# One level of Strassen's algorithm in the feed-forward products of a hybrid decoder step, in two token halves

## The chip, the cores and the metric

The kernel runs on one core of a Trainium2 chip. The metric is the device time of one execution in microseconds (us), the median of several runs. The engines are named as the profile names them: PE is TensorE (matmuls), PEld its weight loads, DVE is VectorE, ACT is ScalarE, POOL is GpSimd, and SP only issues DMAs here. SBUF is the on-chip memory, PSUM the memory that matmuls write.

## The reference

One layer of a decoder runs for 1024 prompt tokens and 8 sample tokens with the same weights. The change touches its last two lines, the output projection of the cross attention and the feed-forward part.

```python
x = x + token_mix(rms_norm(x, norm_mix_g))            # convolution group and gated linear attention
x = x + cross_attn(rms_norm(x, norm_xa_g), mk, mv)    # its last product is  o @ w_xo, 1024 x 1024
h = rms_norm(x, norm_ffn_g)
x = x + jnp.square(jax.nn.relu(h @ w_up)) @ w_down    # w_up 1024 x 4096, w_down 4096 x 1024
y = rms_norm(x, final_g)
```

## The kernel before

Everything is kept with features on the 128 partitions and tokens along the row: `x_res` is 8 blocks of 128 features by T = 1032 tokens (8 sample tokens and 1024 prompt tokens). All weights come as numbered tiles of 1024 inputs by 128 outputs (512 KB). Each tile is one product: 8 blocks of inputs (k), three matmuls each for every one of three token blocks of 344 columns, 72 matmuls in all (`tile_product`, L1305).

Three matmuls, since each fp32 factor is split into a high part (the value rounded to fp32r) and a low part (the value minus the high part); high by high, high by low and low by high are summed in PSUM. So every operand needs a copy, done on ACT, and a subtraction. For a weight tile, ACT makes the high part in one instruction (`w_high`, L765) and POOL the low part in two instructions of 128x512 (`lo`, L676):

```python
gp.tensor_tensor(split(t, slot)[:, 1, part, :], src,
                 split(t, slot)[:, 0, part, :].bitcast(F32), ALU.subtract).then_inc(w_low_done, 1)
```

The order on each engine is written out by hand, with semaphores between the engines; each engine works strictly through its own list. The raw weight tile lies in one of two slots that SP fills (`load_w`), the split tile in one of two, and the result in one of two sets of three PSUM banks.

The last 72 tiles are: 8 of the output projection `w_xo` (from `T_XO`), each followed on DVE by the residual sum and the sum of squares (`residual_tile`, L2195 and L2204), with the operand of the feed-forward made on the way (L1116 on ACT, L1910 on DVE); then 64 of the feed-forward (from `T_FF`), in 4 groups of 8 tiles up and 8 tiles down. After an up tile DVE takes max(.., 0) times the norm's factor out of PSUM (L2374), ACT squares it and copies the high part (L1236, L1239), and DVE subtracts the low part (L2379). After a down tile DVE adds PSUM to `x_res` (L2384). The last two down tiles are computed together by token blocks of 392, 384 and 256 columns (L1845), so that the final norm and the stores of `y` can start early.

## Time and profile before

| what | value |
|---|---|
| median of 3 runs | 1443.41 us (1442.57 to 1444.26) |
| span of the profiled execution | 1441.1 us |
| PE busy | 1424.3 us, 99% of the span |
| DVE, ACT, POOL busy | 571.1, 473.2, 414.3 us |
| feed-forward, first matmul to the end of the span | 704.55 to 1441.1 us |
| granted TensorE clock, mean | 0.999 of full speed |

The span runs from the first to the last instruction. An engine's busy time leaves out its waits. The median of the runs is 2.3 us above the span of the profiled execution, so a sum made on the trace gets 2.3 us added to be compared with a median.

### The profile page before, as it was taken

Reading aid. Unit: us, or ns where it says so; the run is one execution under the profiler, and the core shown is the slowest. Engines: PE = TensorE matmul, PEld = TensorE weight load, DVE = VectorE, ACT = ScalarE, POOL = GpSimd, SP = SyncE. Lnnn points to the kernel's source line nnn. Section 1 sums busy time; section 2 is a strip of 40 time slices with the busy share of each in tenths; the row PEclk is TensorE's granted clock in tenths of the full one; section 3 lists DMA queues with packets and bytes.
Section 4 is the critical chain, followed back from the end, with each engine's and each line's share of the span. In section 5 each row is a group of like instructions: output and inputs, shape, how many; then the busy total and the mean of one; then the engine's idle time right before and its main releaser. Section 6 shows DMA issues by size and latency. Waiting matters only on the chain.

```text
span 1441.1 us, 22538 instructions
## 1 busy us (share of the span) xinstructions
PE 1424.3 (99%) x9509; PEld 1395.9 (97%) x9509; DVE 571.1 (40%) x644; ACT 473.2 (33%) x634; POOL 414.3 (29%) x324
## 2 busy tenths in 40 slices
PE   7999999999999999999999999999999999999997
PEld 7999999997999999899999999999999999999997
DVE  5639998885533655523322111221112211122124
ACT  7662354457524343312332101321003210032224
POOL 6545492227122211012222222222222222222220
PEclk9999999999999999999999999999999999999999
DMA  8511250112524211861111111111111111111113
GB/s 341 168 52 54 57 53 30 42 33 67 228 92 166 98 45 45 285 228 45 44 45 44 59 44 44 44 44 59 44 44 44 44 58 44 44 44 44 45 43 118
DMA packets 47455, 114.12 MB, mean 79 GB/s; under 512 B 7768, under 2 KB 23448, under 8 KB 45984
## 3 DMA queue, kind: packets, MB, share of 16 engines
q1 hardware_dynamic: 47392, 113.22, 24.8%
q8 instruction: 48, 0.79, 0.2%
q14 instruction: 15, 0.12, 0.0%
HBM read 100.90 MB, written 12.30 MB: 79 GB/s over the span
## 4 chain that ended last, share of the span: by engine, by line
PE 96%; ACT 2%; DVE 1%; issue 0%; DMA 0%; SPq 0%; DVEq 0%; ACTq 0%
PE ps L1305 60%; PE ps L1418 16%; PE ps L1712 6%; PE ps L1435 3%; PE m L1386 2%; PE ps L1746 1%; PE ps L1665 1%; PE m L1625 1%; PE ps L1845 1%; PE ps L1725 1%; PE m L1689 1%; PE m L1638 1%; PE ps L1656 0%; PE m L1540 0%; DVE x_res L2432 0%
## 5 line engine op out<-in xcount | busy, mean ns | idle before, releaser
L676 POOL TENSOR_TENSOR w_split<-w_raw,w_split 128x512 fp32r<-128x512 f32 x230 | 313.8, 1385 | 964.8 <-ACT w_split L765 964.7
L1305 PE MATMUL ps<-a_op,w_split 128*128 128x344 f32 x3168 | 499.4, 319 | 0.0
L1305 PEld LDWEIGHTS ps<-a_op,w_split 128*128 128x128 f32 x3168 | 497.8, 188 | 0.5 <-issue 0.5
L1305 PE MATMUL ps<-b_op,w_split 128*128 128x344 f32 x2304 | 362.3, 319 | 0.0
L1305 PEld LDWEIGHTS ps<-b_op,w_split 128*128 128x128 f32 x2304 | 361.7, 188 | 0.0
L1418 PE MATMUL ps<-a_op,w_split 128*128 128x344 f32 x1440 | 232.8, 321 | 0.0
L1418 PEld LDWEIGHTS ps<-a_op,w_split 128*128 128x128 f32 x1440 | 226.6, 188 | 0.4
L765 ACT ACTIVATE w_split<-w_raw 128x1024 fp32r<-128x1024 f32 x116 | 121.7, 1050 | 261.8 <-PE ps L1305 246.0
L2010 DVE SCALAR_TENSOR_TENSOR ps<-conv_in,par,ps 128x1024 f32<-128x1024 f32 x103 | 133.0, 1291 | 3.3
L2374 DVE SCALAR_TENSOR_TENSOR tmp<-ps,rstd 128x1032 f32<-128x1032 f32 x32 | 39.5, 1233 | 211.0 <-PE ps L1305 203.2
L2384 DVE TENSOR_TENSOR x_res<-x_res,ps 128x1032 f32 x24 | 29.5, 1230 | 230.8 <-PE ps L1305 230.8
L1236 ACT ACTIVATE tmp<-tmp 128x1032 f32<-128x1032 f32 x32 | 34.1, 1066 | 259.1 <-DVE tmp L2374 259.1
L1712 PE MATMUL ps<-b_op,w_split 128*128 128x344 f32 x504 | 83.0, 321 | 0.0
L1712 PEld LDWEIGHTS ps<-b_op,w_split 128*128 128x128 f32 x504 | 79.7, 188 | 0.4
L2195 DVE TENSOR_TENSOR x_res<-x_res,ps 128x1032 f32<-128x1032 f32 x22 | 27.0, 1228 | 129.2 <-PE ps L1305 124.8
L2379 DVE TENSOR_TENSOR a_op<-tmp,a_op 128x1032 f32 x32 | 39.5, 1234 | 80.7 <-ACT a_op L1239 80.7
L1116 ACT ACTIVATE b_op<-x_res,par 128x1032 fp32r<-128x1032 f32 x16 | 18.6, 1160 | 101.9 <-DVE x_res L2195 101.9
L1239 ACT ACTIVATE a_op<-tmp 128x1032 f32 x32 | 34.2, 1067 | 4.3
L1435 PE MATMUL ps<-m_op,w_split 128*128 128x256 f32 x192 | 26.8, 302 | 7.7 <-DVE m_op L1910 7.7
L1435 PEld LDWEIGHTS ps<-m_op,w_split 128*128 128x128 f32 x192 | 25.9, 209 | 7.9 <-issue 7.7
L810 ACT ACTIVATE tmp<-x_res 128x1032 f32<-128x1032 f32 x19 | 20.1, 1056 | 33.1 <-DVE x_res L2195 33.0
L1910 DVE SCALAR_TENSOR_TENSOR b_op<-x_res,par,b_op 128x1032 fp32r<-128x1032 f32 x16 | 22.8, 1422 | 19.7 <-ACT b_op L1116 19.7
(266 smaller groups left out, 1122.3 us busy)
## 6 DMA issues: line engine op xcount, KB each, us to landing
w_raw<-in_wt SPq DMA_DIRECT2D x117, 512.0 KB, 3.5
cache_b<-in_cache_v SPq DMA_DIRECT2D x8, 1024.0 KB, 11.9
x_in<-in_x SPq DMA_DIRECT2D x4, 1032.0 KB, 9.2
x_spill<-x_res SPq DMA_DIRECT2D x8, 516.0 KB, 2.6
w_more<-in_wt SPq DMA_DIRECT2D x8, 512.0 KB, 6.1
cache_a<-in_cache_k SPq DMA_DIRECT2D x2, 2048.0 KB, 10.9
cache_b<-in_cache_k SPq DMA_DIRECT2D x2, 2048.0 KB, 11.9
x_res<-in_x SPq DMA_DIRECT2D x1, 3096.0 KB, 11.1
```

What stands on the lines that cost most here:

```text
L676: gp.tensor_tensor(split(t, slot)[:, 1, part, :], src, split(t, slot)[:, 0, part, :].bitcast(F32), ALU.subtract).then_inc(w_low_done, 1)
L765: act.activation(split(t, slot)[:, 0, :, :], src, ACT.Copy).then_inc(w_high_done, 1)
L1236: act.activation(tmp[:, j, :], tmp[:, j, :], ACT.Square).then_inc(scalar_step, 1)
L1239: act.activation(dst, tmp[:, j, :], ACT.Copy).then_inc(hidden_high, 1)
L1305: last = pe.matmul(ps[:, c0 // CB, 0:w], w_split[:, slot, wp, k, :], src[:, k, xp, c0:c0 + w], start=(k == 0 and j == 0), stop=(k == KT - ...
L1418: last = pe.matmul(PS[0][:, b, 0:CB], w_split[:, p % 2, wp, k, :], a_op[:, k, xp, b * CB:(b + 1) * CB], start=(k == 0 and j == 0), stop=(k ...
L1435: last = pe.matmul(bank, w_[:, wp, k, :], m_op[:, k, xp, :], start=(n % 2 == 0 and k == 0 and j == 0), stop=(n % 2 == 1 and k == KT - 1 an ...
L1712: last = pe.matmul(PS[0][:, b, 0:CB], w_split[:, t % 2, wp, k, :], b_op[:, k, xp, b * CB:(b + 1) * CB], start=(k == 0 and j == 0), stop=(k ...
L2010: link(dve.scalar_tensor_tensor(out=conv_acc, in0=src, scalar=t_, in1=conv_acc, op0=ALU.mult, op1=ALU.add))
L2374: dve.scalar_tensor_tensor(out=cols(tmp[:, j, :]), in0=pcols(bank_of(T_FF + j)), scalar=0.0, in1=cols(rstd[:, :]), op0=ALU.max, op1=ALU.mu ...
L2379: dve.tensor_tensor(dst, tmp[:, j, :], hi, ALU.subtract).then_inc(hidden_low, 1)
L2384: dve.tensor_tensor(x, x, pcols(bank_of(T_FF + j)), ALU.add).then_inc(ps_free, 1)
```

## The change

The tokens are cut into two halves of HT = 516 columns, and each half into two quarters of Q = 258. The feed-forward is done for the first half, all 8 groups of it, and then for the second. One step takes two weight tiles (output blocks p and p+4) and one token half. It views the weights as 2 x 2 blocks (inputs 0-511 and 512-1023 by the two output blocks, A11, A12, A21, A22) and the activations as 2 x 2 blocks (the two halves of the inputs by the two token quarters), and computes the product by Winograd's form of Strassen's algorithm: 7 block products in place of 8. A block product is 4 blocks of inputs by three matmuls of 258 columns, 12 matmuls, so a step has 84. There are 64 steps; the last is done by the plain product, in blocks of 258, 172 and 86 columns.

The weight factors of a step are A11, A12, A22 and four sums S1 to S4; POOL makes the sums, ACT the high parts, DVE five of the low parts and POOL two. They lie in a ring of 8 slots. The activation factors are B11, B12, B21, B22 and four sums T1 to T4, seven of them used (`u_op` for the up products, `d_op` for the down products); DVE makes the sums and the low parts. The seven products are added up by DVE out of PSUM into four quarter results. All weight tiles are loaded once for each half. The norm's factor is applied to the activations ahead of the up product now. Six of the eight output-projection tiles are done in two halves too, so that the first half can start earlier.

```diff
+STEPS = [(half, g, kind, p) for half in range(2) for g in range(FG) for kind in ("up", "down") for p in range(KT // 2)]
+N_ST = len(STEPS)
+LAST_STEP = N_ST - 1
+NTH = [sum(STEPS[r][2] == STEPS[s][2] for r in range(s)) for s in range(N_ST)]
+GROUP = [s // KT for s in range(N_ST)]
+SWITCH = N_ST // 2 - KT // 2
+SUM_STEPS = range(N_ST // 2 + 4, N_ST // 2 + 8)
+NORM_STEP = N_ST // 2 + 13
+SCALE_STEPS = (47, 52, 53, 54)
+COMBOS = ("A11", "S2", "S1", "S3", "A12", "S4", "A22")
+LAST_COMBOS = ("A11", "A12", "A21", "A22")
+HIGH_ORDER = ("A11", "S2", "A12", "S1", "S3", "A22", "S4")
+DVE_LOWS = ("A11", "S2", "S1", "S3", "S4")
+POOL_LOWS = ("A12", "A22")
+FACTOR = (B11, T2, T1, T3, B21, B22, T4)
+BANK = (0, 1, 2, 3, 0, 2, 3)
...
+            def load_pair(s):
+                for i, t in enumerate(step_tiles(s)):
+                    if s == 0:
+                        sp.wait_ge(w_low_done, 2 * (T_SPLIT - 1 + i))
+                    elif s == 1:
+                        sp.wait_ge(squares_summed, 19)
+                    else:
+                        sp.wait_ge(comb_sums, 4 * (s - 1))
+                        sp.wait_ge(comb_high, 7 * (s - 1))
+                        sp.wait_ge(comb_low_dve, len(DVE_LOWS) * (s - 1))
+                        sp.wait_ge(comb_low_pool, len(POOL_LOWS) * (s - 1))
+                    r = (2 * s + i) % 4
+                    sp.dma_start(ff_raw[r], WT[t]).then_inc(w_loaded[RAW_LOADED[r]], 16)
...
+            for s in range(N_ST):
+                if s == LAST_STEP:
+                    for name in POOL_LOWS:
+                        comb_low(s, name)
+                    continue
+                s1, s3, s4 = (comb_raw(comb_of(s, name)) for name in ("S1", "S3", "S4"))
+                wait_raw(gp, s, "A21")
+                wait_comb_free(gp, comb_of(s, "S1"))
+                comb_sum(s1, raw_part(s, "A21"), raw_part(s, "A22"), ALU.add)
+                wait_raw(gp, s, "A11")
+                gp.wait_ge(comb_sums, 4 * s + 1)
+                if s >= 1:
+                    wait_comb_low(gp, s - 1, "S2")
+                comb_sum(s2_raw[:, :, :], s1, raw_part(s, "A11"), ALU.subtract)
+                wait_comb_free(gp, comb_of(s, "S3"))
+                comb_sum(s3, raw_part(s, "A11"), raw_part(s, "A21"), ALU.subtract)
+                comb_low(s, "A12")
+                wait_comb_free(gp, comb_of(s, "S4"))
+                gp.wait_ge(comb_sums, 4 * s + 2)
+                comb_sum(s4, raw_part(s, "A12"), s2_raw[:, :, :], ALU.subtract)
+                comb_low(s, "A22")
...
+            def comb_top(s, name):
+                if s == LAST_STEP and name not in LAST_COMBOS:
+                    return
+                c = comb(comb_of(s, name))
+                wait_comb_free(act, comb_of(s, name))
+                if name[0] == "A":
+                    wait_raw(act, s, name)
+                else:
+                    act.wait_ge(comb_sums, 4 * s + int(name[1]))
+                act.activation(c[:, 0], comb_low_from(s, name), ACT.Copy).then_inc(comb_high, 1)
...
+            def factors(half, k):
+                lo_ = u_f32[:, k, 1, :, :]
+                r = halves2(rstd[:, half_cols(half)])
+                dve.wait_ge(rstd_ready, 4 + half)
+                for m, dst in ((k, lo_[:, B11:B12 + 1, :]), (k + 4, lo_[:, B21:B22 + 1:B22 - B21, :])):
+                    link(dve.scalar_tensor_tensor(out=dst, in0=halves2(x_res[:, m, half_cols(half)]),
+                                                  scalar=par[:, G_FF + m:G_FF + m + 1], in1=r, op0=ALU.mult, op1=ALU.mult))
+                link(dve.tensor_tensor(lo_[:, T1:T3 + 1, :], lo_[:, B12:B22 + 1, :], lo_[:, B11:B12 + 1, :], ALU.subtract))
+                link(dve.tensor_tensor(lo_[:, T2, :], lo_[:, B22, :], lo_[:, T1, :], ALU.subtract))
...
+            def add_first(s):
+                dve.wait_ge(product_done, 7 * s + 2)
+                dve.wait_ge(p1_read, s + 1)
+                dve.tensor_tensor(u2, p1[:, :], bank(s, 1), ALU.add).then_inc(c_step, 1)
...
+            for s in range(LAST_STEP):
+                kind, p = STEPS[s][2:]
+                after_up = s >= 1 and STEPS[s - 1][2] == "up"
+                if s >= 1:
+                    add_c21(s - 1)
+                    if not after_up:
+                        x_rest(s - 1)
+                if after_up and p == 0:
+                    hidden_sums(s - 1)
+                comb_low(s, "S4")
+                if after_up and p == 0:
+                    hidden_low(s - 1, "sums")
+                    hidden_last_sum(s - 1)
+                    hidden_low(s - 1, "rest")
+                elif after_up:
+                    hidden_sums(s - 1)
+                    hidden_last_sum(s - 1)
+                if s == SWITCH + KT // 2:
+                    factor_rest(1, 3)
+                add_first(s)
+                comb_low(s + 1, "A11")
+                add_second(s)
+                if after_up and p:
+                    hidden_low(s - 1, "all")
+                if s in SUM_STEPS and s > SUM_STEPS[0]:
+                    final_add(2 * (s - SUM_STEPS[0]))
+                if s - 1 >= LAST_STEP - 3:
+                    end_add(STEPS[s - 1][3])
+                add_c22(s)
+                comb_low(s + 1, "S2")
+                comb_low(s + 1, "S1")
+                if s == LAST_STEP - 1:
+                    comb_low(s + 1, "A21")
+                if SWITCH < s < SWITCH + KT // 2:
+                    factor_rest(1, s - SWITCH - 1)
+                if kind == "down":
+                    x_first(s)
+                add_c12(s)
+                if kind == "down":
+                    x_second(s)
+                elif p == 3:
+                    hidden_low(s, "first")
+                comb_low(s + 1, "S3")
+                if s in SUM_STEPS:
+                    final_add(2 * (s - SUM_STEPS[0]) + 1)
+                if s in SCALE_STEPS:
+                    final_scale(2 * SCALE_STEPS.index(s))
+                    final_scale(2 * SCALE_STEPS.index(s) + 1)
+                if SWITCH <= s < SWITCH + KT // 2:
+                    factors(1, s - SWITCH)
+            add_c21(LAST_STEP - 1)
...
+            def bank_free(s, i):
+                if s == 0 and i == 0:
+                    pe.wait_ge(ps_free, T_SPLIT - 1)
+                if s == 0 and i == 1:
+                    pe.wait_ge(sums_read, 9)
+                if s == 1 and i in (0, 2):
+                    pe.wait_ge(sums_read, 11)
+                if s == NORM_STEP + 1 and i in (0, 2):
+                    pe.wait_ge(sums_read, 13)
+                if s >= 2 and i == 0:
+                    wait_c11_read(pe, s - 2)
+                if s >= 2 and i in (1, 2, 3):
+                    pe.wait_ge(c_step, 5 * (s - 2) + (1, 4, 5)[i - 1])
+                if i >= 4:
+                    pe.wait_ge(c_step, 5 * s + i - 3)
...
+            def product(s, i, ks=range(KT // 2)):
+                op = u_op if STEPS[s][2] == "up" else d_op
+                if ks[0] == 0:
+                    wait_comb_low(pe, s, COMBOS[i])
+                    bank_free(s, i)
+                weights = comb(comb_of(s, COMBOS[i]))
+                for k in ks:
+                    factor_wait(s, i, k)
+                    for j, (wp, xp) in enumerate(((0, 0), (0, 1), (1, 0))):
+                        last = pe.matmul(SETS[s % 2][BANK[i]][:, 0:Q], weights[:, wp, k, :], op[:, k, xp, FACTOR[i], :],
+                                         start=(i < 4 and k == 0 and j == 0),
+                                         stop=(k == KT // 2 - 1 and j == 2), skip_group_check=(i >= 4))
+                if ks[-1] == KT // 2 - 1:
+                    last.then_inc(product_done, 1)
```

What the engines' lists hold now is shown at three places. The first is DVE's list in the up phase of the kernel before, from one loop's body, two tiles:

```order
L2374 SCALAR_TENSOR_TENSOR tmp<-ps,rstd 128x1032 [waits tile_done]
L2376 ISA
L2379 ISA [waits hidden_high]
L2379 TENSOR_TENSOR a_op<-tmp,a_op 128x1032
L2373 REGISTER_ALU
L2374 SCALAR_TENSOR_TENSOR tmp<-ps,rstd 128x1032 [waits tile_done]
L2376 REGISTER_ALU
L2379 ISA [waits hidden_high]
L2379 REGISTER_ALU
L2379 TENSOR_TENSOR a_op<-tmp,a_op 128x1032
```

It is 2 working instructions for each tile of 72 matmuls. Below is one step of 84 matmuls after an up step (the added L2865 to L2880 make the sums of the hidden activations, L2890 their low parts, L2807 the weights' low parts, L2815 to L2836 add up products out of PSUM); L2836 and one more L2807 close the step. Of these L2815, L2823, L2828, L2832 and L2836 read PSUM and one SBUF tensor, the others two SBUF tensors:

```order
L2865 TENSOR_TENSOR d_f_115<-d_f_115 128x516 [waits hid_square]
L2874 TENSOR_TENSOR d_f_115<-d_f_115 128x258 [waits vector_step]
L2880 TENSOR_TENSOR d_f_115<-d_f_115 128x258 [waits hid_raw,hid_square]
L2815 TENSOR_TENSOR spare<-p_123,m 128x258 [waits p1_read,product_done]
L2807 TENSOR_TENSOR comb_a<-w_raw,comb_a 128x512 [waits comb_high]
L2823 TENSOR_TENSOR d_f_115<-spare,ps 128x258 [waits c_step,product_done]
L2890 TENSOR_TENSOR d_op<-d_f_115,d_op 128x1806 [waits hid_high]
L2828 TENSOR_TENSOR d_f_115<-d_f_115,ps 128x258 [waits c_step,product_done]
L2807 TENSOR_TENSOR comb_a<-s_raw,comb_a 128x512 [waits comb_high]
L2807 TENSOR_TENSOR comb_b<-comb_b_120,comb_b 128x512 [waits comb_sums,comb_high]
L2832 TENSOR_TENSOR d_f_115<-spare,ps 128x258 [waits product_done]
L2807 TENSOR_TENSOR comb_b<-comb_b_120,comb_b 128x512 [waits comb_high]
```

It is 14 working instructions now, 9 of which read two SBUF tensors. The second place is the same engine in a down step that follows a down step; here L2845 to L2855 add to `x_res`, and one L2836 closes the step:

```order
L2855 TENSOR_TENSOR x_res<-x_res,spare 128x516 [waits c_step]
L2807 TENSOR_TENSOR comb_b<-comb_b_120,comb_b 128x512 [waits comb_high]
L2815 TENSOR_TENSOR spare<-p_123,m 128x258 [waits p1_read,product_done]
L2807 TENSOR_TENSOR comb_a<-w_raw,comb_a 128x512 [waits comb_high]
L2823 TENSOR_TENSOR spare<-spare,ps 128x258 [waits c_step,product_done]
L2828 TENSOR_TENSOR spare<-spare,ps 128x258 [waits c_step,product_done]
L2807 TENSOR_TENSOR comb_a<-s_raw,comb_a 128x512 [waits comb_high]
L2807 TENSOR_TENSOR comb_a<-comb_a_119,comb_a 128x512 [waits comb_sums,comb_high]
L2845 TENSOR_TENSOR x_res<-x_res,ps 128x258 [waits product_done]
L2832 TENSOR_TENSOR spare<-spare,ps 128x258 [waits product_done]
L2850 TENSOR_TENSOR x_res<-x_res,spare 128x258 [waits c_step]
L2807 TENSOR_TENSOR comb_a<-comb_a_119,comb_a 128x512 [waits comb_high]
```

In the kernel before a down tile has the one instruction L2384 there; now a step has 13, 7 of which read two SBUF tensors (L2845 reads PSUM). The third place is POOL's list. Before, in the feed-forward loop (two tiles, the last rows are the loop's own):

```order
L676 TENSOR_TENSOR w_split<-w_raw,w_split 128x512 [waits w_high_done]
L676 TENSOR_TENSOR w_split<-w_raw,w_split 128x512
L672 REGISTER_ALU
L676 TENSOR_TENSOR w_split<-w_raw,w_split 128x512 [waits w_high_done]
L676 TENSOR_TENSOR w_split<-w_raw,w_split 128x512
L735 REGISTER_ALU
L735 COMPARE_AND_BRANCH
```

And now, one step (L914 are the sums S1, S2, S3 and S4, L919 the low parts of A12 and A22):

```order
L914 TENSOR_TENSOR comb_a_119<-w_raw 128x512 [waits product_done,w_loaded0]
L914 TENSOR_TENSOR s_raw<-comb_a_119,w_raw 128x512 [waits comb_low_dve,comb_sums,w_loaded1]
L914 TENSOR_TENSOR comb_a_119<-w_raw 128x512 [waits product_done]
L919 TENSOR_TENSOR comb_a<-w_raw,comb_a 128x512 [waits comb_high]
L914 TENSOR_TENSOR comb_a_119<-w_raw,s_raw 128x512 [waits comb_sums,product_done]
L919 TENSOR_TENSOR comb_a<-w_raw,comb_a 128x512 [waits comb_high]
```

POOL's instructions keep their shape of 128x512, each with two SBUF inputs; there are 2 for each tile of 72 matmuls before, and 6 for each step of 84 now.

## Rows read from the trace of the kernel before

**Rows 1.** The page: the chain that ended last, by engine and by line

```profile
PE 96%; ACT 2%; DVE 1%; issue 0%; DMA 0%; SPq 0%; DVEq 0%; ACTq 0%
PE ps L1305 60%; PE ps L1418 16%; PE ps L1712 6%; PE ps L1435 3%; PE m L1386 2%; PE ps L1746 1%; PE ps L1665 1%; PE m L1625 1%; PE ps L1845 1%; PE ps L1725 1%; PE m L1689 1%; PE m L1638 1%; PE ps L1656 0%; PE m L1540 0%; DVE x_res L2432 0%
```

**Rows 2.** Windows: busy us of each engine, with counts; feed-forward, then end

```profile
704.55:1406.75 702.20, 701.88 (x4472) 701.59 (x4471) 125.55 (x101) 148.73 (x145) 167.58 (x124) 1.00 0.15 46
1406.75:1441.10 34.35, 27.02 (x172) 25.98 (x170) 17.95 (x27) 15.33 (x23) 3.55 (x2) 0.94 0.35 124
```

**Rows 3.** Waits, 745 to 1400 us: us in total, times, longest us

```profile
POOL w_split L676 <- ACT w_split L765: 506.3, 59, 12.2
DVE x_res L2384 <- PE ps L1305: 230.8, 24, 10.1
```

**Rows 4.** Timeline of PE: start us, us, instruction, count

```profile
796.46 90.61 PE L1305 MATMUL ps<-a_op,w_split 128*128 128x344 f32 x576
886.91 90.53 PE L1305 MATMUL ps<-b_op,w_split 128*128 128x344 f32 x576
...
477.57 2.98 PE L1625 MATMUL m<-k_op,a_op 128*128 128x256 f32 x24
480.39 3.94 PE L1712 MATMUL ps<-b_op,w_split 128*128 128x344 f32 x24
...
211.66 1.95 PE L1386 MATMUL m<-acc,k_t 128*128 128x128 f32 x16
213.36 4.03 PE L1418 MATMUL ps<-a_op,w_split 128*128 128x344 f32 x24
```

**Rows 5.** Groups of DVE and ACT by shape: busy us, mean ns of one

```profile
L2379 DVE TENSOR_TENSOR a_op<-tmp,a_op 128x1032 f32 x32 | 39.5, 1234 | 80.7 <-ACT a_op L1239 80.7
L2258 DVE TENSOR_TENSOR a_op<-ps,a_op 128x512 fp32r<-128x512 f32 x16 | 10.7, 688 | 8.0 <-ACT a_op L1176 8.0
L2407 DVE TENSOR_TENSOR x_res<-x_res,ps 128x256 f32<-128x256 f32 x2 | 0.8, 420 | 0.8 <-PE ps L1845 0.8
L1239 ACT ACTIVATE a_op<-tmp 128x1032 f32 x32 | 34.2, 1067 | 4.3
L1142 ACT ACTIVATE v_op<-v_raw 128x512 fp32r<-128x512 f32 x4 | 2.5, 620 | 0.0
L917 ACT ACTIVATE conv_in<-ps 128x344 f32<-128x344 f32 x12 | 5.5, 458 | 34.4 <-PE ps L1418 34.3
```

**Rows 6.** Timeline, DVE instructions that follow one another without a wait

```profile
303.39 0.69 DVE L2040 TENSOR_TENSOR q_t<-q_t,tmp 128x512 f32<-128x512 f32 x1
303.99 0.73 DVE L2066 COPY_PREDICATED sc_t<-mask,m 128x512 f32<-128x512 int8 x1
```

**Rows 7.** Timeline, DVE reading PSUM and one SBUF tensor beside POOL

```profile
171.78 2.56 POOL L676 TENSOR_TENSOR w_split<-w_raw,w_split 128x512 fp32r<-128x512 f32 x2 [7.14 <-ACT w_split L765]
171.98 6.59 DVE L2010 SCALAR_TENSOR_TENSOR ps<-conv_in,par,ps 128x1024 f32<-128x1024 f32 x5
```

**Rows 8.** Timeline of DVE and POOL around 316 us

```profile
314.89 1.23 DVE L2109 TENSOR_TENSOR rstd<-rstd,tmp 128x1032 f32<-128x1032 f32 x1
315.03 4.47 POOL L676 TENSOR_TENSOR w_split<-w_raw,w_split 128x512 fp32r<-128x512 f32 x2 [13.92 <-ACT w_split L765]
316.23 2.13 DVE L2109 TENSOR_TENSOR rstd<-rstd,conv_in 128x1032 f32<-128x1032 f32 x1
318.28 1.76 DVE L2040 TENSOR_TENSOR q_t<-q_t,tmp 128x512 f32<-128x512 f32 x1
```

**Rows 9.** The same in the feed-forward, after an up tile

```profile
732.70 1.23 DVE L2379 TENSOR_TENSOR a_op<-tmp,a_op 128x1032 f32 x1 [2.57 <-ACT a_op L1239]
733.46 2.86 POOL L676 TENSOR_TENSOR w_split<-w_raw,w_split 128x512 fp32r<-128x512 f32 x2 [5.09 <-ACT w_split L765]
```

**Rows 10.** Timeline: the last matmuls, and the end

```profile
1429.79 2.71 PE L1845 MATMUL ps<-a_op,w_split 128*128 128x256 f32 x21
1435.50 2.48 DVE L2432 TENSOR_TENSOR x_res<-x_res,ps 128x512 f32<-128x512 f32 x4 [0.80 <-PE ps L1861]
```

740 lines of the change are left out of this document (544 added, 196 removed).

## The prediction

> **What bounds the kernel now.** I read the chain of work that ended last first: PE holds 96% of it, and the matmuls of `tile_product` alone 60% [rows 1]. Then the windows: in the feed-forward PE is busy for all of its 702.2 us at full clock (the 1.00 in the row), while DVE has 125.6, ACT 148.7 and POOL 167.6 us of work there [rows 2]. The waits say the same from the other side: POOL stood 506 us for ACT, and DVE 231 us for PE in the down tiles alone [rows 3]; nobody keeps PE waiting. So what counts is the time of a tile on PE: 8 tiles of 72 matmuls start 90.45 us after one another's group, 11.31 us a tile and 157.0 ns for 344 columns [rows 4]. Two tiles, an up and a down, take 22.62 us.
>
> **PE's part.** 24 matmuls of 256 columns take 2.82 us, 117.5 ns each [rows 4]; with the slope to 344 columns (39.5 ns for 88) 258 columns cost 118.4 ns. A step of 84 is 9.95 us, where the tile it stands for took 11.31: PE alone would gain 1.36 us a step, 86 us over 63 steps. The rule for the gap of back-to-back matmuls (the Trainium skill, "TensorE: Matmul & The Clock Gate", section "Back-to-back issue gap") gives 110.0 ns for 258 columns, an estimate, and 9.24 us a step. For 256 columns it gives 109.2 ns against the row's 117.5, so the measurement decides.
>
> **The work that PE's tiles must be fed with.** From the rows, DVE takes 1.23 us for 1032 elements a partition, 0.69 for 512 and 0.42 for 256 [rows 5], by the line through them 0.42 for 258 and 2.04 for 1806. Instructions that follow at once start 0.09 us before the one ahead ends (0.60 apart, for 0.69) [rows 6]. A step after an up step ("heavy", 32 of the 63) has 5 low parts of weights at 0.60, the 516 at 0.60, two 258 at 0.33, the 1806 at 1.95 and 5 PSUM readers at 0.33: 7.9 us, and 8.1 with 0.2 for sums that wait for one another (a guess between none and 0.1 for each of four). The other 31 steps ("light") have 5 times 0.60, 0.60, 0.33 and 6 PSUM readers at 0.33: 5.9 us. ACT takes 1.07 us for 1032, 0.62 for 512, 0.46 for 344 [rows 5], so 0.39 for 258 and 1.73 for 1806: a heavy step is 7 high parts (4.34), one copy, one relu and one square (1.17), 516 twice (1.24), 258 twice (0.78), 1806 once: 9.3 us. POOL has 6 instructions at 1.28 (half of 2.56 [rows 7]), 7.7 us. Each engine taken alone stays under PE's 9.95.
>
> **But DVE and POOL exclude each other.** Around 316 us both have instructions with two SBUF inputs [rows 8]. DVE's first ends at 316.12. POOL's pair began at 315.03 and ends at 319.50, 4.47 us for what takes 2.56 elsewhere. DVE's second ends at 318.36 after 2.13 us in place of 1.23, its third at 320.04 after 1.76 in place of 0.69. The ends fit one story: POOL runs from 316.12 to 317.26 (1.14), DVE to 318.36 (1.10), POOL to 319.50 (1.14), DVE to 320.04 (0.54). One of them holds the way for a whole instruction. The feed-forward shows it for the very pair of kinds that the change multiplies: DVE's subtraction for the hidden low part ends at 733.93, and POOL's pair, begun at 733.46, takes 2.86 in place of 2.56 [rows 9]. A DVE instruction with one operand in PSUM does not do this: POOL's pair takes 2.56 right beside five of them in a row [rows 7]. The Trainium skill ("SBUF — State Buffer", section "Who interferes with whom") states both halves as a rule, an exclusive lock with DVE instructions of two SBUF inputs on the one side and GpSimd's reads on the other; it is the rule that speaks against this change, and the trace agrees.
>
> So the holds add up: POOL 6 x 1.14 = 6.84 us a step. DVE 0.54 for 512 and 1.10 for 1032, thus 0.27 for 258, 0.55 for 516, 1.93 for 1806. Heavy: 5 x 0.54 + 0.55 + 2 x 0.27 + 1.93 = 5.72, with POOL's 12.56 us. Light: 2.70 + 0.27 + 0.55 = 3.52, with POOL's 10.36 us. A pair cannot be shorter than 22.92 us, above the 22.62 of before and far above PE's 19.90. Before, the same sum was 1.10 + 4 x 1.14 for a pair, 5.7 us.
>
> **What the step takes.** The lists are strict, DVE's is the full one, and each POOL instruction in its way costs it what is left of 1.14 us. Hidden is what DVE does beside POOL: a PSUM reader (0.33) follows a locked-out instruction in some 5 of 9 places, which makes 6 x 5/9 x 0.33 = 1.1, and 0.5 for starts that overlap the wait. Heavy: 8.1 + 6.84 - 1.6 = 13.3. Light: 5.9 + 6.84 - 1.6 = 11.2. The bounds: nothing but the holds, 12.56 and 10.36; and nothing hidden, with 0.4 of round trips, 15.3 and 12.8. I take the middle since the 1.14 us are rarely met whole. What is late next: PE's fifth, sixth and seventh product wait for DVE's reading of the banks within the same step (`bank_free`), so PE has no way around it.
>
> **The rest of the change.** The six output-projection tiles in halves: 576 matmuls of 258 columns for 432 of 344, 68.2 us for 67.8, and wider sums of squares, +1.3. Their DVE list carries the factors of the first half (four times 2.9 + 1.95), next to POOL's low parts: per half tile 7.9 us against PE's 5.7, about four times, of which one tile of slack is hidden: +8 (0 to 20). The second half's factors in steps 28 to 31: 4 x 4.85 = 19.4; final sums, scales and end sums 7 x 0.6 + 8 x 0.63 + 5 x 0.6 = 12.2; four more 258 at 0.33, 1.3; eight turns from up to down, split into smaller instructions, 4.8. Together 37.7 (28.5 by holds alone). DMA doubles to two tiles a step; at 46 GB/s it is far from mattering [rows 2]. The end: 48 matmuls of 258 columns and 96 of 172 and 86, which I take at the 106 ns of 128 columns (16 in 1.70 us [rows 4]), 15.9 us; sums 0.9; from the last wide matmul to the end of the span it is 1441.1 - 1432.5 = 8.6 now [rows 10], 8.0 with narrower last blocks: 24.8, for 34.35 before [rows 2].
>
> **The sum.** The feed-forward starts at 704.55 in the profiled execution, of 1441.1. After: 704.55 + 1.3 + 8 + 32 x 13.3 + 31 x 11.2 + 37.7 + 24.8 = 1549.2, and 2.3 for the median above this execution: 1552 us, 7.5% slower.
>
> **The rivals.**
> The holds alone (11%): DVE and POOL take turns without a loss. 704.55 + 1.3 + 4 + 723.1 + 28.5 + 24.8 + 2.3 = 1489. For it: rows 8 show three hand-overs without a gap. Against it: DVE must also read PSUM for 1.65 to 2 us a step, and waits for ACT and PE.
> Nothing hidden, or PE's clock falls (16%): 114 us more by the upper bounds, 1665. PE would idle a quarter of the time in many small pieces, where the trace has it idle hardly at all and at the full 2.4 GHz; at 1.2 GHz a step's matmuls would take 19.9 us, 6.6 to 8.7 more than forecast for every step so spent.
> PE stays the bound (10%): the exclusion does not take hold, since the holds of these instructions are shorter than in rows 8. Then 63 x 9.95 = 626.9 and 704.55 + 1.3 + 4 + 626.9 + 24.8 + 2.3 = 1364. It decides at a pair of (736.55 - 24.8 - 1.3 - 8 - 37.7) / 31.5 = 21.1 us: below it the change is faster, and a hold of POOL of under 0.99 us would do it. Rows 8 and 9 speak against it with instructions of the same shapes. By the skill's matmul gap it would be 1319.
> Unchanged (2%), by bounds that happen to cancel: a pair of 21.1.
>
> **How the numbers follow.** The forecast itself has 61%, 1510 to 1610. To hold 8 in 10 the range takes in the holds alone and part of the longer case: 1485 to 1650. A measurement of this kernel tells some 0.2% from no change. Faster by more 0.10, within 0.02, slower 0.88.
>
> **What would show it.** In the profile after: PE's busy share in the feed-forward near 80%, its waits for DVE on `c_step` or the weights' low parts; POOL's 128x512 at 1.6 us and more, DVE's at 0.9 and more, in place of 1.28 and 0.69; heavy steps near 13.3 us and light ones near 11.2; the granted clock still at full speed; the start of the first step some 8 us late. Wrong would be POOL at 1.28 us while DVE runs: then the exclusion failed. If waits for ACT lead the list, the round trips were under-counted.

## The result, and the profile after

The change makes the kernel slower: 1609.8 us (median of 4 runs, 1608.9 to 1613.5) against 1443.35 us for the kernel before on the same chip, a ratio of 1.116 with a 95% interval of 1.114 to 1.117. The forecast was 1552 us, with a range of 1485 to 1650: the direction and the range held, the likeliest number was 58 us short.

The profiled execution has a span of 1611.7 us. The first fence is from its page: busy time of each engine, then the busy share and TensorE's granted clock in 40 slices.

```profile
PE 1434.1 (89%) x10477; PEld 1385.0 (86%) x10477; DVE 1257.1 (78%) x1497; ACT 768.9 (48%) x1284; POOL 872.2 (54%) x588
...
DVE  5569988855345562377999999999999999999994
...
PEclk9999999999999999988998998999799999989898
```

A slice is 40.3 us, and the feed-forward begins at the end of the 18th. From the 20th on DVE shows a 9 in all but the last, and the clock, which was full in the feed-forward of [rows 2], dips. The next fence is the windows view: first the loop of the 63 steps (723.25 is its first matmul, 1580.78 the end of its last), then the end; columns as in [rows 2].

```profile
723.25:1580.78 857.53, 711.72 (x5302) 691.81 (x5303) 797.16 (x922) 437.18 (x781) 609.38 (x377) 0.93 0.23 79
1580.62:1611.70 31.08, 21.79 (x162) 21.15 (x160) 11.38 (x30) 12.59 (x24) 0.00 (x0) 0.75 0.30 69
```

In the loop PE is busy for 712 of 857.5 us (83%), DVE for 797 (93%). In [rows 2] it was 100% and 18%: the bound has moved from PE to DVE. Groups by shape, 723 to 1590 us, tell what DVE does with that time:

```profile
L2807 DVE TENSOR_TENSOR comb_a<-comb_a,comb_a 128x512 fp32r<-128x512 f32 x141 | 195.0, 1384 | 12.3 <-ACT comb_a L1470 12.3
...
L2865 DVE TENSOR_TENSOR d_f<-d_f 128x516 f32<-128x516 f32 x24 | 37.4, 1557 | 0.0
...
L2815 DVE TENSOR_TENSOR spare<-p,m 128x258 f32<-128x258 f32 x63 | 26.1, 414 | 5.0 <-ACT p L1478 3.1 <-PE m L2201 1.7
```

```profile
L919 POOL TENSOR_TENSOR comb_a<-w_raw,comb_a 128x512 fp32r<-128x512 f32 x48 | 83.5, 1741 | 31.9 <-ACT comb_a L1470 31.3
```

An instruction of 128x512 that took 688 ns in [rows 5] takes 1384 here, and this one of POOL's 1741 instead of 1280 [rows 7]. The one with an operand in PSUM (L2815) keeps its 0.41 us. Timelines of DVE and of POOL from one stretch show how:

```profile
1017.16 0.41 DVE L2836 TENSOR_TENSOR spare<-spare,ps 128x258 f32<-128x258 f32 x1
1017.61 1.72 DVE L2855 TENSOR_TENSOR x_res<-x_res,spare 128x516 f32<-128x516 f32 x1
1019.25 1.77 DVE L2807 TENSOR_TENSOR comb_a<-comb_a,comb_a 128x512 fp32r<-128x512 f32 x1
1020.94 0.41 DVE L2815 TENSOR_TENSOR spare<-p,m 128x258 f32<-128x258 f32 x1
```

```profile
1017.46 1.31 POOL L914 TENSOR_TENSOR comb_a<-raw_more 128x512 f32<-128x512 f32 x1 [0.77 <-PE m L2201]
1018.91 1.56 POOL L914 TENSOR_TENSOR s_raw<-comb_a,raw_more 128x512 f32<-128x512 f32 x1
```

POOL's first ends at 1018.77, DVE's 516 at 1019.33, POOL's second at 1020.47, DVE's 512 at 1021.02: the ends follow one another by 0.56, 1.14 and 0.55 us. It is the pattern of [rows 8], with the same 1.14 and 0.54. Last, two of the waits from 730 to 1580 us (us in total, times, longest):

```profile
POOL comb_a L914 <- PE m L2201: 93.0, 35, 6.4
PE ps L2201 <- DVE spare L2815: 92.0, 37, 5.3
```

PE waits for `add_first`, the first of DVE's reads of the banks.

### The profile page after: what moved, and what is told of

Its sections match the earlier page's. It is cut to its first block and busy times, and to the rows that moved or that the text cites. A ratio compares the mean times of both kernels' runs of the same rounds, so it can differ in the third digit from the quotient of the medians.

```text
span 1611.7 us, 26800 instructions
## 1 busy us (share of the span) xinstructions
PE 1434.1 (89%) x10477; PEld 1385.0 (86%) x10477; DVE 1257.1 (78%) x1497; ACT 768.9 (48%) x1284; POOL 872.2 (54%) x588
## 3 DMA queue, kind: packets, MB, share of 16 engines
q8 instruction: 84, 1.38, 0.4%
## 5 line engine op out<-in xcount | busy, mean ns | idle before, releaser
L852 POOL TENSOR_TENSOR w_split<-w_raw,w_split 128x512 fp32r<-128x512 f32 x114 | 155.0, 1383 | 418.4 <-ACT w_split L968 418.2
L2201 PE MATMUL ps<-u_op,comb_a 128*128 128x258 f32 x1728 | 245.6, 303 | 57.5 <-DVE spare L2815 42.6
L2201 PEld LDWEIGHTS ps<-u_op,comb_a 128*128 128x128 f32 x1728 | 235.4, 209 | 65.2 <-issue 65.1
L2201 PE MATMUL ps<-d_op,comb_a 128*128 128x258 f32 x1668 | 225.3, 290 | 38.5 <-DVE spare L2815 27.6
L2201 PEld LDWEIGHTS ps<-d_op,comb_a 128*128 128x128 f32 x1668 | 213.9, 195 | 44.1 <-issue 33.3
L1745 PE MATMUL ps<-a_op,w_split 128*128 128x344 f32 x1440 | 232.8, 321 | 0.0
L1745 PEld LDWEIGHTS ps<-a_op,w_split 128*128 128x128 f32 x1440 | 226.6, 188 | 0.4
L2807 DVE TENSOR_TENSOR comb_a<-comb_a,comb_a 128x512 fp32r<-128x512 f32 x141 | 195.0, 1384 | 12.3 <-ACT comb_a L1470 12.3
L2201 PE MATMUL ps<-u_op,comb_b 128*128 128x258 f32 x576 | 84.7, 302 | 30.9 <-DVE spare L2815 21.8
L914 POOL TENSOR_TENSOR comb_a<-raw_more 128x512 f32<-128x512 f32 x46 | 71.1, 1545 | 66.5 <-PE m L2201 60.5
L919 POOL TENSOR_TENSOR comb_a<-w_raw,comb_a 128x512 fp32r<-128x512 f32 x48 | 83.5, 1741 | 31.9 <-ACT comb_a L1470 31.3
L2201 PE MATMUL ps<-d_op,comb_b 128*128 128x258 f32 x564 | 83.7, 310 | 15.1 <-issue 13.6
L1470 ACT ACTIVATE comb_a<-comb_a 128x512 fp32r<-128x512 f32 x141 | 86.3, 620 | 21.5 <-POOL comb_a L914 20.4
L914 POOL TENSOR_TENSOR comb_a<-w_raw 128x512 f32<-128x512 f32 x48 | 73.7, 1536 | 41.5 <-PE m L2201 32.5
L1632 PE MATMUL ps<-a_op,w_split 128*128 128x344 f32 x576 | 91.5, 320 | 0.0
L1632 PEld LDWEIGHTS ps<-a_op,w_split 128*128 128x128 f32 x576 | 90.6, 188 | 0.5 <-issue 0.5
L919 POOL TENSOR_TENSOR comb_a<-raw_more,comb_a 128x512 fp32r<-128x512 f32 x48 | 80.9, 1687 | 11.3 <-ACT comb_a L1470 11.1
L2890 DVE TENSOR_TENSOR d_op<-d_f,d_op 128x1806 fp32r<-128x1806 f32 (+2 forms) x40 | 71.5, 1787 | 19.9 <-ACT d_op L1511 19.9
```

Of the source, the lines that this page charges most:

```text
L852: gp.tensor_tensor(split(t, slot)[:, 1, part, :], src, split(t, slot)[:, 0, part, :].bitcast(F32), ALU.subtract).then_inc(w_low_done, 1)
L914: gp.tensor_tensor(out, in0, in1, op).then_inc(comb_sums, 1)
L919: gp.tensor_tensor(c[:, 1], comb_low_from(s, name), c[:, 0].bitcast(F32), ALU.subtract).then_inc(comb_low_pool, 1)
L1470: act.activation(c[:, 0], comb_low_from(s, name), ACT.Copy).then_inc(comb_high, 1)
L1632: last = pe.matmul(ps[:, c0 // CB, 0:w], w_split[:, slot, wp, k, :], src[:, k, xp, c0:c0 + w], start=(k == 0 and j == 0), stop=(k == KT - ...
L1745: last = pe.matmul(PS[0][:, b, 0:CB], w_split[:, p % 2, wp, k, :], a_op[:, k, xp, b * CB:(b + 1) * CB], start=(k == 0 and j == 0), stop=(k ...
```

## The experiments

Names: the "changed kernel" is the one of 1609.8 us. "Theory A" is the prediction's: a step costs DVE's own work plus POOL's holds. "Rival B" says that the round trips between the engines set the step, "rival C" that TensorE does, at its fallen clock. All times are medians; the kernel before took 1442.9 to 1443.5 beside them.

**pool_writes: GpSimd writes and doesn't read.**

```
-                gp.tensor_tensor(out, in0, in1, op).then_inc(comb_sums, 1)
+                gp.memset(out, 0.5).then_inc(comb_sums, 1)
...
-                gp.tensor_tensor(c[:, 1], comb_low_from(s, name), c[:, 0].bitcast(F32), ALU.subtract).then_inc(comb_low_pool, 1)
+                gp.memset(c[:, 1].bitcast(F32), 0.5).then_inc(comb_low_pool, 1)
```

> In the feed-forward part GpSimd's six instructions of a step (four sums, two low parts of weights) write a constant and read nothing; their places, waits and signals stay, so the weights are not the reference's. Changed kernel: 1609.8 us; its 63 steps took 857 us, 13.6 each, of which TensorE's matmuls are 10.15. Theory A (VectorE and GpSimd exclude each other when both read SBUF, and each step pays their sum): the sum is gone, VectorE's own 9.1 us of a heavy step lie under TensorE's 10.15, steps fall to 10.2-10.9 us, and the kernel to 1390-1440 us, with the granted clock near 1.00 again. Rival B (the round trips between VectorE, ScalarE and TensorE set the step): their lengths stay, 1560-1610 us. Rival C (TensorE's clock falls for another reason than its waits): clock stays at 0.96, and 1500 us or more.

1419.9 us, ratio 0.984 (0.982 to 0.986), the only kernel with all its matmuls that comes out under the one before. The loop in windows, and two groups of 730 to 1400 us:

```profile
721.78:1388.70 666.92, 648.09 (x5302) 642.87 (x5303) 513.77 (x922) 437.34 (x781) 197.40 (x377) 0.99 0.30 102
```

```profile
L2807 DVE TENSOR_TENSOR comb_a<-comb_a,comb_a 128x512 fp32r<-128x512 f32 x138 | 94.8, 687 | 25.1 <-ACT comb_a L1470 25.1
...
L914 POOL MEMSET comb_a<- 128x512 f32 x138 | 72.6, 526 | 186.0 <-PE m L2201 168.0 <-PE ps L2201 18.0
```

PE is busy for 648 of 666.9 us, at a clock of 0.99, and DVE's instruction is back at 687 ns. Theory A holds; rivals B and C fail. The memset is also shorter than the real instruction (0.53 us for 1.28), so this run alone doesn't separate "reads nothing" from "is shorter"; the next ones do. But the 687 ns, with 377 writes of POOL in the same loop, say that a write holds nobody up.

**third_matmuls: a third of TensorE's work.**

```
-                    for j, (wp, xp) in enumerate(((0, 0), (0, 1), (1, 0))):
+                    for j, (wp, xp) in enumerate(((0, 0),)):
...
-                                         stop=(k == KT // 2 - 1 and j == 2), skip_group_check=(i >= 4))
+                                         stop=(k == KT // 2 - 1 and j == 0), skip_group_check=(i >= 4))
```

> Of the three matmuls that a block product makes for each k only the first (high by high) is issued, in the 63 steps before the end; the rest of the kernel is that of the changed kernel, and the products lack their low parts. Theory A (the sum of VectorE and GpSimd sets the step): TensorE's work of a step falls from 10.15 to 3.4 us, but heavy steps stay within 5% of 14.7 us; light steps lose what little TensorE's slow pieces cost: 1560-1615 us in all. Rival C (TensorE is the bound after all, at its fallen clock): 1450 us or less. Rival B (round trips): each of the seven products of a step is 1 us shorter between its start and its signal; a chain through two or three of them loses 2-3 us a step: 1420-1490 us.

1601.4 us: taking away two thirds of the matmuls gives 0.5%. The loop:

```profile
721.91:1566.76 844.85, 429.87 (x1773) 374.73 (x1774) 794.44 (x922) 431.95 (x780) 615.17 (x377) 0.59 0.24 80
```

PE is busy for 282 us less than in the changed kernel, and the loop is 12.7 us shorter. What a slower clock had added to PE's work in the changed kernel is part of those 282 us, so it can't have cost the loop more than about these 12.7. Neither PE's work, nor its fallen clock, nor the length of its products sets the step. Rivals B and C fail.

**pool_writes_third: both edits.**

> Both edits of the first two kernels: GpSimd's six step instructions write a constant and read nothing, and each block product issues one matmul of three (TensorE 3.4 us a step). With GpSimd reading, a third of the matmuls took 1601.4 us; with it only writing and all matmuls 1419.9. Theory A (each step costs VectorE's own time plus GpSimd's holds): with neither GpSimd nor TensorE in the way the steps are VectorE's own time, heavy 9.1-9.5 us, light 6.1-6.8: about 500 us and 25 of second-half extras for the 667 of the kernel with writes: 1280 us, 1255-1320. The difference to 1601 over 6 x 63 instructions is then the price of one GpSimd instruction on VectorE's path, 0.75-0.92 us. Rival B (the chain over VectorE, ScalarE and TensorE keeps steps near 10 us even with short products): 1380 us or more.

1325.3 us, 5 us above the 1255 to 1320 of theory A and far below rival B's 1380. The loop:

```profile
720.91:1290.30 569.39, 356.95 (x1773) 321.28 (x1774) 497.42 (x922) 428.38 (x780) 191.34 (x377) 0.71 0.36 119
```

This is what the prediction called DVE's own time, with nobody in the way: 497.4 us busy and 72.0 without an instruction. The difference to the run before is 276.1 us for 378 instructions, 0.73 us each, a little under the 0.75 expected. What I had missed are the 72 us.

**pool_lows_twice: two more instructions a step for GpSimd.**

```
-                gp.tensor_tensor(c[:, 1], comb_low_from(s, name), c[:, 0].bitcast(F32), ALU.subtract).then_inc(comb_low_pool, 1)
+                for j in range(2):
+                    last = gp.tensor_tensor(c[:, 1], comb_low_from(s, name), c[:, 0].bitcast(F32), ALU.subtract)
...
+                last.then_inc(comb_low_pool, 1)
```

> GpSimd makes each of its two low parts of a step twice, the second over the first with the same values (126 instructions of 128x512 more). Theory A: each shuts VectorE out for 1.14 us less the 0.2 that VectorE's own gaps hide, so 0.93 us for each on the path: +117 us, 1700-1740 us. Rival B or C: GpSimd is busy 7.8 of a step's 13.6 us without them, so 2.3-3.2 us more fit into its idle time: 1605-1625 us.

1706.4 us: 96.6 more for 126 instructions, 0.77 us each, in the range of theory A (1700 to 1740, from a price of 0.93 and so 117 us). POOL was idle for 248 of the loop's 857.5 us, and yet two more instructions for it do not fit in.

**all_dve: GpSimd does nothing in the feed-forward, VectorE all of it.**

```
+            def own_sum(s, n):
...
+                dve.tensor_tensor(out, raw_part(s, a) if isinstance(a, str) else a,
+                                  raw_part(s, b) if isinstance(b, str) else b, op).then_inc(comb_sums, 1)
...
                 add_first(s)
+                own_sum(s + 1, 1)
+                own_sum(s + 1, 2)
                 comb_low(s + 1, "A11")
                 add_second(s)
+                own_sum(s + 1, 3)
```

(and likewise the fourth sum behind `add_c12`, the low part of A12 behind that of S1, the low part of A22 behind that of S4)

> VectorE makes all four sums and all seven low parts of a step itself (six instructions of 128x512 more a step), GpSimd does nothing in the feed-forward part; all values are the reference's. Theory A: a step costs VectorE's own work alone: heavy 9.1 + 6 x 0.62 = 12.8 us, light 6.1 + 3.7 = 9.8, where TensorE's 10.15-10.3 bounds it; 32 x 12.8 + 31 x 10.3 + some 38 of second-half extras = 767 us for 857: 1520 us, 1490-1545. So taking GpSimd's help away makes the kernel faster by 4-7%, though still slower than the kernel before. Rival B or C (no exclusion on the path; VectorE just gets more to do): slower than 1610 us, towards 1650-1700, since its busy time a step rises.

1518.1 us (expected 1520), ratio 1.052. The helper was worth less than nothing: 378 instructions more on the busiest engine, and the kernel 91.7 us faster. The loop:

```profile
728.04:1485.27 757.23, 673.03 (x5302) 653.67 (x5303) 719.76 (x1299) 437.48 (x780) 0.00 (x0) 0.98 0.27 90
```

DVE's busy time fell from 797.2 to 719.8 although it has 377 instructions more.

**dve_lows_written: VectorE's low parts of weights write a constant.**

```
-                dve.tensor_tensor(c[:, 1], comb_low_from(s, name), c[:, 0].bitcast(F32), ALU.subtract).then_inc(comb_low_dve, 1)
+                dve.memset(c[:, 1].bitcast(F32), 0.5).then_inc(comb_low_dve, 1)
```

> VectorE's five low parts of weights of a step write a constant and read nothing (so the weights' low parts are not the reference's); GpSimd's six instructions read and compute as in the changed kernel. Theory A with its condition (VectorE shuts GpSimd out, and is shut out, only when it reads two SBUF inputs): the five lie beside GpSimd's work at their own length; GpSimd's 7.7 us and VectorE's rest fit under TensorE's 10.15: steps 10.2-11.7 us, 1425-1480 us in all. Rival (any instruction of VectorE and GpSimd exclude each other, or it is GpSimd's own work that is slow): only what a write is shorter than a subtraction comes off, some 5 x 0.3 us a step: 1500 us or more.

1483.2 us (1478.9 to 1487.8), 3 us above theory A's range (1425 to 1480) and 17 below the rival's 1500. The size alone doesn't decide; the timeline does, where both kinds stand side by side:

```profile
1018.61 1.30 POOL L914 TENSOR_TENSOR s_raw<-comb_a,raw_more 128x512 f32<-128x512 f32 x1
1018.87 1.33 DVE L2880 TENSOR_TENSOR d_f<-d_f 128x258 f32<-128x258 f32 x1
1019.87 1.46 POOL L914 TENSOR_TENSOR comb_b<-raw_more 128x512 f32<-128x512 f32 x1
...
1020.58 0.48 DVE L2807 MEMSET comb_a<- 128x512 f32 x1
```

The subtraction of 258 columns, which reads two SBUF tensors and has 0.42 us of its own, is held to 1.33 until POOL's instruction has ended (1019.91) and 0.29 more; the memset inside POOL's third takes its own 0.48, as the 317 from 722 to 1448 us do (485 ns on average). So it is not any DVE instruction that is shut out. My range took all holds off, but the hidden block's sums and low part, which still read, stay exposed (the 258 in the fence is one of them). That this is what the 3 us are is likely and not shown.

**dve7_pool4: GpSimd keeps the sums, VectorE takes all seven low parts.**

```
+            def own_low(s, name):
+                wait_comb_high(dve, s, name)
...
                 comb_low(s, "S4")
+                own_low(s, "A22")
...
                 comb_low(s + 1, "S1")
+                own_low(s + 1, "A12")
```

> Between the changed kernel (VectorE 5 low parts, GpSimd 4 sums and 2 low parts, 1609.8 us) and the one in which VectorE does all eleven (1518.1): GpSimd keeps the four sums, VectorE makes all seven low parts; all values are the reference's. Theory A: an instruction of 128x512 costs the step its hold by GpSimd (0.92 us) or its own time on VectorE (0.62-0.69) wherever it stands; six moved gave 91.7 us, so two give a third: 1579 us, 1565-1592. Rival (the gain came from one wait, that of TensorE or ScalarE for GpSimd's sums, which stay here): 1605-1640 us.

1615.9 us (1614.7 to 1617.6): a miss for theory A, and inside the range of the rival (1605 to 1640), by which the gain hangs on a wait for GpSimd's sums. Nothing was gained where 31 us were expected. The loop:

```profile
724.22:1585.16 860.94, 714.47 (x5302) 697.79 (x5303) 786.99 (x1048) 436.52 (x780) 393.80 (x248) 0.92 0.23 79
```

DVE's busy time fell by 10 us, but the time in which it had none rose from 60.4 to 74.0, and POOL stood idle for 467 us. So theory A's equal price fails here, and I ran the other split to see which of the two kinds of instruction it hangs on.

**dve9_pool2: VectorE makes the sums, GpSimd only the low parts of A12 and A22.** (The kernel all_dve with these two lists:)

```
+            for s in range(N_ST):
+                for name in POOL_LOWS:
+                    comb_low(s, name)
...
-                own_low(s, "A22")
...
-                own_low(s + 1, "A12")
```

> The other split: VectorE makes the four sums and its five low parts, GpSimd only the low parts of A12 and A22; all values are the reference's. Known: VectorE all eleven 1518.1 us, GpSimd the four sums 1615.9, GpSimd all six 1609.8. Theory A as it stood (each instruction of GpSimd costs the same wherever it stands): a third of the 91.7 us on top of 1518.1: 1549 us, 1540-1558. Theory A with place (the sums, issued by GpSimd one after another while VectorE subtracts from SBUF, cost VectorE their whole hold; the two low parts, which wait for ScalarE and come one by one, cost little more than VectorE's own 0.69 us for the same work): 1512-1530 us, and VectorE's busy time falls by 126 x 0.69 = 87 us less the holds, some 80. Rival (what matters is only that GpSimd reads at all, as its release of the buffers is late): near 1600.

1548.7 us (1546.8 to 1549.7): the two low parts on GpSimd cost what the equal price gives (1549), and the refinement by place that I had formed after the last run (1512 to 1530) falls. With the four sums alone the equal price fell short by 37 us (1579 against 1615.9), and the two low parts on top of the sums cost nothing (1609.8). So the price of a hand-over can't be added up from one split to the next. The loop:

```profile
727.98:1516.43 788.45, 687.45 (x5302) 669.03 (x5303) 749.95 (x1172) 437.37 (x781) 202.29 (x128) 0.96 0.25 86
```

**high_first: the order on ScalarE in the six tiles in halves.**

```
+                w_high(t + 2, t % 2)
                 act.wait_ge(ps_free, t + 1)
...
                 act.activation(x_sq, x_res[:, m + 2, half_cols(half)], ACT.Square).then_inc(square_done, 1)
-                w_high(t + 2, t % 2)
```

> The changed kernel, but in the six tiles in halves ScalarE makes the high part of the weights of half tile t+2 ahead of the square of half tile t, so that it no longer waits for VectorE's residual addition first; all values are the reference's. In the changed kernel TensorE waits 1.8, 1.5 and 3.8 us for GpSimd's low parts there, which wait for these high parts, and then 4.7 us for VectorE. If VectorE's own queue there (9.8 us a half tile with the factors in it, against TensorE's 6.2) sets when the first Strassen product starts, the first waits go and the last grows: first product at 720-723 us, 1606-1611 us in all. If the order on ScalarE sets it, the first product starts at 715-717, and the kernel takes 1602-1604 us.

1614.4 us, from 1609.6 to 1618.4: no gain, and a little above both ranges. Of the waits of PE from 640 to 730 us the three for POOL are gone, and these two are there:

```profile
PE ps L2201 <- DVE comb_b L2807: 9.5, 1, 9.5
PE ps L2144 <- DVE x_res L2779: 4.6, 2, 3.1
```

The first was 4.7 us in the changed kernel, the second wasn't there. The first Strassen product starts at 726.0 (723.3 in the changed kernel), so the order on ScalarE doesn't set the entry, and what is left in front of the first product is a wait for DVE; the start itself is 3 us later than I gave.

**low_later: the hidden block's low part behind three more instructions.**

```
                 add_second(s)
-                if after_up and p:
-                    hidden_low(s - 1, "all")
...
                 comb_low(s + 1, "S1")
+                if after_up and p:
+                    hidden_low(s - 1, "all")
```

> The changed kernel with one instruction of VectorE in another place: the low part of the hidden block (1806 elements a partition), which there waits 19.9 us in all for ScalarE's high part in 35 steps, comes three additions and low parts later, when that part is long done; values are the reference's. VectorE has no instruction for 60 us of the loop, and 20 of them are this wait. If these round trips are a term of the step beside the sum of VectorE and GpSimd, the wait goes and the kernel takes 15-25 us less, 1585-1595. If the waits only fill with others of GpSimd or ScalarE (the hold of 1.14 us has to be met in any case), 1604-1614 us.

1625.2 us (1621.1 to 1625.9), 15 more: neither expectation. Groups by shape, this kernel, 723 to 1590 us:

```profile
L2807 DVE TENSOR_TENSOR comb_a<-comb_a,comb_a 128x512 fp32r<-128x512 f32 x141 | 184.1, 1306 | 17.3 <-ACT comb_a L1470 17.3
L2890 DVE TENSOR_TENSOR d_op<-d_f,d_op 128x1806 fp32r<-128x1806 f32 x24 | 75.2, 3134 | 0.0
...
L2807 DVE TENSOR_TENSOR comb_a<-s_raw,comb_a 128x512 fp32r<-128x512 f32 x47 | 41.1, 874 | 16.1 <-ACT comb_a L1470 16.1
```

and the one group of the changed kernel that answers to the second of them:

```profile
L2890 DVE TENSOR_TENSOR d_op<-d_f,d_op 128x1806 fp32r<-128x1806 f32 x24 | 48.9, 2038 | 9.7 <-ACT d_op L1511 9.7
```

Only 9.7 of the 19.9 us of waits stood at the place that was moved; the others belong to the steps that split the low part. The 9.7 are gone, and in their place each of the 24 is held for 1.10 us (26.3 in all). The other groups are held less, so DVE's busy time falls by 5.0 us all the same (792.2 in the loop). But the waits for ACT's high parts in the two groups of L2807 grow from 12.3 and 2.9 to 17.3 and 16.1, and DVE's time without an instruction from 60.4 to 75.3. The wait has moved to other waits and grown.

**all_dve_low_later: the same move without GpSimd.**

> The same move in the kernel in which VectorE makes all sums and low parts (1518.1 us), where this wait is 5.9 us in 8 steps of the loop: 1512-1518 us if round trips add to the step; the same 1518 within 3 us if not. Under neither theory does it come under the 1443 of the kernel before, since VectorE's 720 us of work in the loop are more than TensorE's 648.

1518.2 us beside 1518.1, and DVE's wait for this high part is still 5.9 us in 8 steps: those belong to the other form of `hidden_low` ("rest"), which the move doesn't touch. The form that is moved had no wait in all_dve, so this run can't separate the two expectations; it shows only that without POOL the place of the instruction makes no difference. The kernel stays above the one before, as does every split that was run. The PE-bound pool_writes (1419.9) shows what the seven products give here, 1.6%, when GpSimd's part holds nobody up.

## Why the prediction was right, and where it was 58 us short

**The mechanism.** Right, by its own signs: PE's share in the loop is 83% (80 named), POOL's 128x512 take 1.62 us on average (1.43 to 1.80 by group) and DVE's low parts of weights 1.30 (1.04 to 1.38), and PE waits for `c_step`. The sign for under-counted round trips came too: waits for ACT lead DVE's list. Without GpSimd's reads the loop takes 666.9 us, 191 less, and PE is the bound; with a third of the matmuls as well it takes 569.4, 288 less. A price, as against a hold, is what an instruction of POOL costs after what is hidden of it: I had 6.84 less 1.6 for six, 0.87 us, and the kernels' times give 0.73 to 0.77. The break-even of the prediction, a hold of under 0.99 us, was worked out with nothing hidden and can't be set beside a price. By the forecast's own terms a pair of 21.1 us leaves 21.1 - 8.1 - 5.9 = 7.1 for twelve instructions, a price of 0.59, and the measured one is above that.

**The loop, 857.5 us for 810.5.** The forecast's three terms against the windows of the changed kernel and of pool_writes_third:

- DVE's own work, 32 x 8.1 + 31 x 5.9 + 37.7 = 479.8: measured 497.4 busy.
- The holds less what they hide, 63 x (6.84 - 1.6) = 330.1: measured 797.16 - 497.42 = 299.7, or 0.80 us for each of 377.
- DVE without an instruction, which I had put at nothing (only the upper bound had 0.4 us a step for round trips): 857.53 - 797.16 = 60.4 us.

The first two miss by +17.6 and -30.4 and cancel in part, which is luck. The step that failed is the third: "I take the middle", with no round trips in it. (Two slips in the same step: 5.9 + 6.84 - 1.6 is 11.14 and went in as 11.2, 2 us in all; with nothing hidden a light step is 5.9 + 6.84 + 0.4 = 13.1, not 12.8, so that rival's 1665 should be about 1675.) The steps show the same, taken from one `add_first` to the next. In the repeating group of eight they are 11.5, 14.7, 14.7 and 16.1 us apart in the heavy half, 14.3 on average where I had 13.3, and 9.9, 13.3, 8.9 and 13.1 in the light half, 11.3 where I had 11.2. Of the 60 us, waits for ACT account for 43 in the waits view: 19.9 for the hidden block's high part, 20.0 for those of the weights, 3.1 for the first copy.

**Where those 60 us come from** the four splits tell in part. By the windows, DVE is without an instruction for 37.5 us with GpSimd idle (757.23 - 719.76), 38.5 with the two low parts on GpSimd, 74.0 with the four sums and 60.4 with all six. So some 23 us or more go with the sums being GpSimd's. DVE's waits in the loop say where, in the changed kernel first and then in all_dve:

```profile
DVE d_op L2890 <- ACT d_op L1511: 19.9, 35, 1.0
DVE comb_a L2807 <- ACT comb_a L1470: 15.2, 32, 3.1
DVE comb_b L2807 <- ACT comb_b L1470: 4.8, 5, 1.0
```

```profile
DVE comb_a L2777 <- ACT comb_a L1440: 15.4, 26, 2.4
DVE d_op L2884 <- ACT d_op L1481: 5.9, 8, 1.0
```

14.0 us of the difference are the wait for the hidden block's high part: in all_dve three of the sums stand on DVE's list between `add_first` and that low part, so DVE has work while ACT makes the copy. Only 4.6 are waits for the weights' high parts. With the four sums alone on GpSimd the same two waits take 16.7 and 33.3 us; there the weights' part grows by 17.9, and late sums are the likely reason (in the changed kernel 66.5 us of ACT's waits from 730 to 1580 us are for POOL's s_raw alone), though no run takes them away by themselves. That is also why dve7_pool4 gained nothing: DVE's busy time fell by 10, and its idle time rose by 14. By busy time the price of a GpSimd instruction hardly depends on the split, with 0.60 us for each instruction that DVE took over (0.59 in all_dve): 0.80 us with six a step, 0.86 with the four sums ((787.0 - 497.4 - 126 x 0.60) / 248), 0.80 with the two low parts ((750.0 - 497.4 - 250 x 0.60) / 128). Moving the wait alone was tried in low_later, and other waits grew by more. Of the 37.5 us without GpSimd 26.3 are waits for ACT and 2.6 for PE; nothing was run to take these away, and why a sum costs 0.06 us more than the rest no run tells.

**The clock.** "The granted clock still at full speed" was wrong. PE waited 2.84 us for `add_first` before 879.95, and the windows around it are (the clock is the third number from the right):

```profile
877.20:880.60 3.40, 0.65 (x3) 0.68 (x4) 3.29 (x5) 1.09 (x1) 1.99 (x2) 0.79 0.67 266
880.60:884.00 3.40, 3.40 (x18) 3.40 (x18) 2.88 (x4) 3.21 (x7) 1.66 (x1) 0.50 0.00 0
884.00:887.40 3.40, 3.40 (x23) 3.40 (x23) 3.40 (x4) 1.71 (x4) 3.33 (x3) 0.71 0.00 0
```

At 0.50, that is 1.2 GHz, PE works on for 3.4 us with 18 matmuls. From 870.4 to 873.8 us, at 1.00, it had done 31. The rival feared 6.6 to 8.7 us for every step so spent. But PE was not what was waited for: by third_matmuls all of PE's extra time is worth at most about 12.7 us in the loop. The wrong sign hence did little harm to the sum there.

**The entry, 17.4 us for 8.** The first Strassen product starts at 723.25, not at 713.85 (704.55 + 1.3 + 8). High_first rules out the order on ScalarE; what is left is DVE's queue: residual addition, factors and low parts for four half tiles in a row. PE's timeline in the changed kernel:

```profile
693.06 6.03 PE L2144 MATMUL ps<-a_op,w_split 128*128 128x258 f32 x48 [1.77 <-POOL w_split L852]
700.54 6.03 PE L2144 MATMUL ps<-a_op,w_split 128*128 128x258 f32 x48 [1.45 <-POOL w_split L852]
710.34 8.22 PE L2144 MATMUL ps<-a_op,w_split 128*128 128x258 f32 x48 [3.77 <-POOL w_split L852]
723.25 2.30 PE L2201 MATMUL ps<-u_op,comb_b 128*128 128x258 f32 x9 [4.69 <-DVE comb_b L2807]
```

The estimate had 7.9 us of DVE a half tile. In DVE's timeline the residual additions at 686.76, 696.74, 706.55 and 716.36 are 9.8 to 10.0 us apart, and between the second and the third 2.6 of that are waits for ACT, 0.70 for the square and 1.85 for the copy of the factors. These round trips were left out there too, as in the loop.

**The end, 31.1 us for 24.8.** The last wide matmul ends at 1600.22, 19.6 us after the start of the end where I had 16.8; in the timeline the last 24 of them tell why:

```profile
1592.13 1.47 PE L2255 MATMUL ps<-b_op,comb_b 128*128 128x86 f32 x12
1593.42 1.52 PE L2255 MATMUL ps<-d_op,comb_a 128*128 128x86 f32 x12
...
1595.39 2.27 PE L2255 MATMUL ps<-b_op,comb_a 128*128 128x86 f32 x12
1597.45 2.77 PE L2255 MATMUL ps<-d_op,comb_a 128*128 128x86 f32 x12
```

Twelve of 86 columns start 1.29 us after the twelve before (107.5 ns each, forecast 106), and take 2.06 and more at the lowered clock (0.69 from 1595.07 to 1597.40 and 0.50 to 1600.30 by the windows). In pool_writes, where it is still full until 1404.60, the same 24 take 3.1 us in place of 4.8, so here the clock did cost some 1.8 us. From the last wide matmul to the end of the span it is 11.5 us, where 8.0 had been put. The rounds of DVE, ACT and PE are not what is longer: DVE's last instruction ends 5.2 us behind that matmul, 5.5 in the kernel before. Behind it stand 6.3 us, before 3.1, in which only the stores of `y` are under way. By the DMA view the last four, of 86 KB, land 4.5 us after their issue (median), where the four of 256 KB in the kernel before took 2.5. Why the smaller ones take longer no run tells.

**The size of a matmul** was right in kind: 12 of 258 columns take 1.44 us (872.64 to 874.08), 120 ns for the 118.4 of the line through the rows, and so 10.1 us a step for 9.95. The Trainium skill's formula ("TensorE: Matmul & The Clock Gate", "Back-to-back issue gap") gives 110.0, an estimate, and the trace doesn't agree.

In sum: loop +47.0, entry +9.4, end +6.3, together 62.7 us of span, against a span forecast of 1549. (The profiled execution is the longest of the four, 3.6 us above their median, so by medians it is 58.)
